# Sample tile of a hybrid layer: states read by 32-column groups, updated by 32-row groups, decays on GpSimd

### Which function is being tuned?

```python
def step(S, xs):                       # gated DeltaNet, S is 128 x 128 per sequence and head, 4 heads
    u_n, w_n, qk_n, qg_n, kd_n, gl_n = xs
    v_new = u_n - jnp.einsum('bhck,bhkv->bhcv', w_n, S)
    o_n = jnp.einsum('bhck,bhkv->bhcv', qg_n, S) + jnp.einsum('bhij,bhjv->bhiv', qk_n, v_new)
    S = S * gl_n[..., None, None] + jnp.einsum('bhck,bhcv->bhkv', kd_n, v_new)
    return S, o_n
...
def step(S, xs):                       # RWKV-7, S is 64 x 64 (value, key) per sequence and head, 8 heads
    r_t, d_t, k_t, v_t, kk_t, a_t = xs
    sa = jnp.einsum('bhvk,bhk->bhv', S, -kk_t)
    S = (S * d_t[:, :, None, :] + sa[..., None] * (kk_t * a_t)[:, :, None, :]
         + v_t[..., None] * k_t[:, :, None, :])
    return S, jnp.einsum('bhvk,bhk->bhv', S, r_t)
...
x = layernorm(alpha * x + (1 + gate1) * mix(gdn, rwkv))
x = layernorm(alpha * x + (1 + gate2) * moe(x * (1 + scale2) + shift2))   # 64 experts, top 8, and a shared one
```

### What does the change do?

Reads: four sequence pairs take 32 columns each. A mask by parity keeps one sequence of each pair, so a masked operand is two copies instead of eight, and a product takes a group of 32 weight columns into 32 rows of the bank: for each head and operand 2 x 4 products. VectorE makes the GDN masks during the inversion (`kqm`), GpSimd those of the RWKV read (`frm`). Updates: a product takes 32 rows (one sequence pair) of both operands, and the moving or the stationary one carries the parity mask (`vnm`, `vtm`, `spm`), which ScalarE applies as a scale per row. GpSimd multiplies the states by their decays, and the RWKV keys by them in advance, so that the RWKV sums are made in the bank: two updates and a product of the decayed state with the identity, with rows and columns as the store wants them. ScalarE copies the four banks out. The first two merge-gate loads are issued ahead of the RWKV store.

The tiles and the banks:

```diff
         hT = hx[:, 0:KC * T].rearrange("p (k t) -> p k t", k=KC)
-        seq_cols = hx[:, KC * T:4096].rearrange("p (s c) -> p s c", s=NSEQ)
+        col_par = hx[:, KC * T:KC * T + 2 * P].rearrange("p (a c) -> p a c", a=2)
+        sp = hx[:, KC * T + 2 * P:KC * T + 2 * P + 512]
...
         gb = Ot
-        vt, F3t, F4t, Zp, W1n, sp = [flat(xs, 512, 512 * i) for i in range(6)]
+        vt, F3t, F4t, Zp, W1n = [flat(xs, 512, 512 * i) for i in range(5)]
         Zraw = flat(ring, 4096, 8192).rearrange("p (s b v) -> p s b v", s=NSEQ, b=PAIRS)
-        sm = flat(ring, 4096, 8192).rearrange("p (a w s c) -> p a w s c", a=2, w=2, s=NSEQ)
+        kqm = flat(ring, 2048, 8192).rearrange("p (b a c) -> p b a c", b=8, a=2)
+        frm = flat(ring, 2048, 10240).rearrange("p (b a c) -> p b a c", b=8, a=2)
+        vnm = flat(ring, 1024, 8192).rearrange("p (a c) -> p a c", a=2)
+        spm = vnm
+        vtm = flat(ring, 1024, 9216).rearrange("p (a c) -> p a c", a=2)
...
-        def upd_bank(h, j):
-
-            return (6 if h % 2 == 0 else 2) + j
+        RT_BANK = [[7, 0, 1], [0, 2, 3]]
+        UPD_BANK, ZST_BANK = [1, 4, 6, 7], [1, 5, 6, 7]
+        ROW32 = [slice(32 * j, 32 * j + 32) for j in range(4)]
```

GpSimd: the parity masks once, then masks, decays and rescalings of the sample tile:

```diff
+            fill(col_par, 0.0)
+            by_par = col_par.rearrange("p a (j w x) -> p a j w x", w=2, x=LS)
+            for a in range(2):
+                fill(by_par[:, a, :, a, :], 1.0)
+            st.do(pool.tensor_tensor(row_par, seq_rows[:, 0:2], seq_rows[:, 2:4], ALU.add))
+            for i in (4, 6):
+                st.do(pool.tensor_tensor(row_par, row_par, seq_rows[:, i:i + 2], ALU.add))
...
             pool.wait_ge(S("proj_mm"), NP_MG)
             pool.wait_ge(S("ab_mm"), 1)
+            pool.wait_ge(S("z_turned"), 8)
+            pool.wait_ge(S("F_ready"), 1)
+            for w, src in enumerate((F1, rwp[:, 0:4, :])):
+                st.do(pool.tensor_tensor(frm[:, 4 * w:4 * w + 4],
+                                         src[:, :, tok(2)].unsqueeze(2).broadcast_to([P, 4, 2, P]),
+                                         col_par.unsqueeze(1).broadcast_to([P, 4, 2, P]), ALU.mult), "seq_prep")
+            pool.wait_ge(S("rw_mm"), HB)
+            for src in (F3, rwp[:, 4:8, :]):
+                v = src[:, :, tok(2)].rearrange("p b (s t) -> p b s t", s=NSEQ)
+                st.do(pool.tensor_tensor(v, v, e_seq[:, :, :].unsqueeze(3).broadcast_to([P, PAIRS, NSEQ, LS]),
+                                         ALU.mult), "seq_prep")
+            pool.wait_ge(S("seq_mm"), HA)
+            pool.wait_ge(S("decay_exp"), 1)
+            for h in range(HA):
+                st.do(pool.tensor_tensor(Ss[:, :, h, :], Ss[:, :, h, :],
+                                         eg[:, 8 + 8 * h:16 + 8 * h].unsqueeze(2).broadcast_to([P, NSEQ, P]),
+                                         ALU.mult), "seq_prep")
+            for b in range(PAIRS):
+                pool.wait_ge(S("seq_mm"), HA + b + 1)
+                st.do(pool.tensor_tensor(Zs[:, :, b, :], Zs[:, :, b, :],
+                                         e_seq[:, b, :].unsqueeze(2).broadcast_to([P, NSEQ, P]), ALU.mult), "seq_prep")
```

SyncE: the stores and the merge-gate loads:

```diff
-            sp_.wait_ge(S("seq_ev"), HA)
-            sp_.dma_start(gdn_s[0].rearrange("s h k v -> k s h v"), Ss).then_inc(S("out"), 16)
-            sp_.wait_ge(S("z_ev"), 16)
+            sp_.wait_ge(S("seq_ev"), 8)
+            sp_.dma_start(gdn_s[0].rearrange("s h k v -> k s h v"), Ss).then_inc(S("gdn_in"), 16)
+
+            def mg_load(i):
+                load(mg_w[i % 3], w_in_v[:, :, OFF_MERGE + 256 * i:OFF_MERGE + 256 * (i + 1)], f"ring{i % 3}")
+
+            sp_.wait_ge(S("z_upd"), 4)
+            mg_load(0)
+            mg_load(1)
+            sp_.wait_ge(S("zst_ev"), 4)
             for h in range(2):
                 for s in range(NSEQ):
                     sp_.dma_start(rwkv_s[0, s, h:HB:2].rearrange("b v k -> v b k"),
-                                  Zraw[64 * h:64 * h + 64, s, :, 64 * h:64 * h + 64]).then_inc(S("out"), 16)
-            n_out += 16 * 17
-            sp_.wait_ge(S("out"), n_out)
-
-            for i in range(8):
-                if i >= 3:
-                    sp_.wait_ge(S("proj_mm"), NP_MG + 2 * (i - 3) + 2)
-                load(mg_w[i % 3], w_in_v[:, :, OFF_MERGE + 256 * i:OFF_MERGE + 256 * (i + 1)], f"ring{i % 3}")
+                                  zst[64 * h:64 * h + 64, s, :, :]).then_inc(S("rwkv_in"), 16)
+            sp_.wait_ge(S("rwkv_in"), 16 * 32)
+            mg_load(2)
+            for i in range(3, 8):
+                sp_.wait_ge(S("proj_mm"), NP_MG + 2 * (i - 3) + 2)
+                mg_load(i)
```

ScalarE:

```diff
-                root(stat[:, 0, 0:4], 2 * q + 1)
+                if t == 2:
+                    act.wait_ge(S("vn"), 1)
+                    for a in range(2):
+                        f(vnm[:, a, :], vn, ACT.Copy, "seq_rhs", hold=False, scale=row_par[:, a:a + 1])
+                else:
+                    root(stat[:, 0, 0:4], 2 * q + 1)
                 mg(q, "av")
 
                 for i, dst in enumerate((vt, F3t, F4t)):
                     act.wait_ge(S("rt_t"), 3 * q + i + 1)
-                    f(dst, bank[[7, 0, 1][i]][:, :], ACT.Copy, "rtok", hold=False)
+                    f(dst, bank[RT_BANK[kind_of(t)][i]][:, :], ACT.Copy, "rtok", hold=False)
+                if t == 2:
+                    act.wait_ge(S("rtok"), 1)
+                    for a in range(2):
+                        f(vtm[:, a, :], vt, ACT.Copy, "seq_rhs", hold=False, scale=row_par[:, a:a + 1])
                 act.wait_ge(S("w1_mm"), q + 1)
...
-                f(W1n, bank[2][:, :], ACT.Copy, "w1n", hold=False, scale=-1.0)
+                f(Zp if t == 2 else W1n, bank[2][:, :], ACT.Copy, "w1n", hold=False, scale=-1.0)
+                if t == 2:
+                    root(stat[:, 0, 0:4], 2 * q + 1)
                 act.wait_ge(S("sp_mm"), q + 1)
-                act.wait_ge(S("gdn_done"), q + 1)
                 f(sp, bank[3][:, :], ACT.Copy, "sp", hold=False)
+                if t == 2:
+                    for a in range(2):
+                        f(spm[:, a, :], bank[3][:, :], ACT.Copy, "seq_rhs", hold=False, scale=row_par[:, a:a + 1])
                 mg(q, "ry")
-                if t < 2:
-                    root(stat[:, 1, 0:8], 2 * q + 2)
-                else:
-                    for i in range(8):
-                        if i == 4:
-                            root(stat[:, 1, 0:8], 2 * q + 2)
-                        act.wait_ge(S("z_turned"), 8 + i + 1)
-                        f(flat(ring, 512, 8192 + 512 * i), bank[i % 4][:, :], ACT.Copy, "z_ev", hold=False)
-            act.wait_ge(S("z_turned"), 17)
+                root(stat[:, 1, 0:8], 2 * q + 2)
+                if t == 2:
+                    for j in range(4):
+                        act.wait_ge(S("z_upd"), j + 1)
+                        f(zst[:, 2 * j:2 * j + 2].rearrange("p s b k -> p (s b k)"), bank[ZST_BANK[j]][:, :],
+                          ACT.Copy, "zst_ev", hold=False)
```

VectorE:

```diff
+            def add_update(r):
+                dve.wait_ge(S("seq_prep"), PREP_S + 2 * r + 2)
+                dve.wait_ge(S("seq_upd"), r + 1)
+                for j in range(4):
+                    sl = Ss[:, 2 * j:2 * j + 2, 2 * r:2 * r + 2, :]
+                    tt(sl, sl, bank[UPD_BANK[j]][:, :].rearrange("p (h s v) -> p s h v", h=2, s=2), ALU.add,
+                       "seq_ev", hold=False)
...
-
-                if t == 2:
-                    for h in range(HA):
-                        if h >= 2:
-                            dve.wait_ge(S("seq_mm"), h - 1)
-                        for w in range(2):
-                            src = qkv[:, 4 * (1 - w) + h, tok(2)]
-                            tt(sm[:, h % 2, w], src.unsqueeze(1).broadcast_to([P, NSEQ, P]), seq_cols[:, :, :],
-                               ALU.mult, "seq_in" if w else None, hold=False)
+                    if t == 2 and l in (1, 2):
+                        w = l - 1
+                        dve.wait_ge(S("z_turned"), 8)
+                        tt(kqm[:, 4 * w:4 * w + 4], qkv[:, 4 * w:4 * w + 4, tok(2)].unsqueeze(2).broadcast_to([P, 4, 2, P]),
+                           col_par.unsqueeze(1).broadcast_to([P, 4, 2, P]), ALU.mult, "seq_in", hold=False)
+
...
-                    def by_seq(h):
-                        if h >= 2:
-                            dve.wait_ge(S("seq_upd"), h - 1)
-                        tt(sm[:, h % 2, 0], vn[:, tok(h)].unsqueeze(1).broadcast_to([P, NSEQ, P]),
-                           over(seq_rows[:, :], P), ALU.mult, "seq_rhs", hold=False)
-
-                    by_seq(0)
-                    for h in range(4):
-                        if h < 3:
-                            by_seq(h + 1)
-                        tt(Ss[:, :, h, :], Ss[:, :, h, :], over(eg[:, 8 + 8 * h:16 + 8 * h], P), ALU.mult)
-                        dve.wait_ge(S("seq_upd"), h + 1)
-                        for j in range(2):
```

(192 more changed lines are left out.)

### Where does the old version spend its time?

How to read it: one execution, slowest core, us unless ns; L and a number is a source line. 1 busy time by engine, 2 the same in 40 slices (tenths; PEclk the granted TensorE clock), 3 DMA queues, 4 the chain that set the end, 5 groups by cost and what they waited for, 6 DMA issues and landing times. The chain is left out here.

```text
span 1520.7 us, 17921 instructions
## 1 busy us (share of the span) xinstructions
PE 1293.1 (85%) x7276; PEld 742.5 (49%) x7276; DVE 535.6 (35%) x1181; ACT 229.4 (15%) x449; POOL 112.9 (7%) x164
## 2 busy tenths in 40 slices
PE   4799999788674988987896999998898889888866
PEld 1445646368453865865444655443343334333322
DVE  0432367745745633633136412211211122111108
ACT  2122352211001021021000121111111111111100
POOL 6000000100000000000000011111111111111100
PEclk8899799879777998999997899999999999999988
DMA  9346610300103101002432478999999999999853
GB/s 331 135 175 229 232 56 0 71 19 2 56 0 105 37 28 56 30 1 90 149 153 105 188 292 317 351 424 424 418 405 404 397 423 406 391 380 390 335 230 159
DMA packets 94672, 319.26 MB, mean 210 GB/s; under 512 B 21270, under 2 KB 36202, under 8 KB 68860
## 3 DMA queue, kind: packets, MB, share of 16 engines
q1 hardware_dynamic: 80104, 290.10, 48.7%
q0 software_dynamic: 11520, 25.19, 4.3%
q10 hardware_dynamic: 2964, 2.80, 0.6%
HBM read 306.90 MB, written 27.92 MB: 220 GB/s over the span
## 5 line engine op out<-in xcount | busy, mean ns | idle before, releaser
L2110 PE MATMUL bank<-ring,MT 128*64 128x512 f32 (+1 forms) x608 | 207.5, 661 | 48.7 <-issue 48.7
L1565 PE MATMUL bank<-hx,ring 128*128 128x384 f32 x416 | 146.7, 517 | 6.8 <-DVE hx L941 5.8
L2110 PEld LDWEIGHTS bank<-ring,MT 128*64 128x64 f32 (+1 forms) x608 | 70.9, 163 | 165.5 <-issue 165.5
L1444 DVE SCALAR_TENSOR_TENSOR gate<-zs,slot_gate,bank 128x256 f32<-128x256 f32 x40 | 19.2, 481 | 325.6 <-ACT zs L911 325.6
L1565 PEld LDWEIGHTS bank<-hx,ring 128*128 128x128 f32 x416 | 84.0, 204 | 67.0 <-issue 10.8
L2110 PE MATMUL bank<-qr,MT 128*64 128x512 f32 (+1 forms) x208 | 102.3, 649 | 1.2 <-issue 1.2
L1688 PE MATMUL bank<-hx,ring 128*128 128x384 f32 x256 | 89.0, 507 | 9.9 <-DMA ring<-in_w_in_dram 9.9
L2095 PE MATMUL bank<-inv,qr 128*64 128x512 f32 (+1 forms) x304 | 94.9, 597 | 0.0
L2110 PE MATMUL bank<-hx,MT 128*128 128x512 f32 (+1 forms) x208 | 91.7, 594 | 0.0
L460 POOL DMA_INDIRECT MT<-h_rows,slot_ids x40 | 40.8, 1020 | 469.7 <-PE bank L2020 449.8
L2095 PE MATMUL bank<-qr 128*64 128x512 f32 (+1 forms) x208 | 72.9, 597 | 0.6 <-ACT qr L915 0.6
(11 more groups left out here) (405 smaller groups left out, 1823.7 us busy)
## 6 DMA issues: line engine op xcount, KB each, us to landing
ring<-in_we_gate_dram SPq DMA_DIRECT2D x38, 1024.0 KB, 13.1
ring<-in_we_up_dram SPq DMA_DIRECT2D x38, 1024.0 KB, 24.7
inv<-in_we_down_dram SPq DMA_DIRECT2D x38, 1024.0 KB, 23.0
qr<-in_we_down_dram SPq DMA_DIRECT2D x26, 1024.0 KB, 22.8
ring<-in_w_ada_dram SPq DMA_DIRECT2D x12, 2048.0 KB, 14.0
ring<-in_w_in_dram SPq DMA_DIRECT2D x7, 2048.0 KB, 8.9
qr<-in_we_gate_dram SPq DMA_DIRECT2D x13, 1024.0 KB, 15.4
qr<-in_we_up_dram SPq DMA_DIRECT2D x13, 1024.0 KB, 26.4
```

What stands on the lines that cost most here:

```text
L1444: V.scalar_tensor_tensor(out=act_t[:, j % 2, :], in0=sil[:, j % 2, :], scalar=slot_gate[:, j % 6:j % 6 + 1], in1=gu_bank(j)[:, DE:2 * DE], ...
L1565: last = mm(bank[4 + n % 4][:, 0:T], ring[:, u, k, tok(c)], hT[:, k, :], start=(k == 0), stop=(k == KC - 1))
L2110: last = mm(two(gu_bank(j)[rows, :]), hgT[:, j % 2, k, rows], gu_w[slot][:, :, k, :], start=(k == 0), stop=(k == KC - 1))
```

### How long did it take before?

| | us |
|---|---|
| time, median of 3 runs | 1523.81 (1521.62 to 1524.05) |
| time of the profiled execution | 1522.55 |
| span of its profile | 1520.7 |
| PE busy (85%) | 1293.1 |
| PE weight loads | 742.5 |
| DVE busy (35%) | 535.6 |
| ACT busy (15%) | 229.4 |
| POOL busy (7%) | 112.9 |

### What did the forecast say?

It took the kernel to be bounded by a serial TensorE-VectorE exchange over the sample tile, some 135 us with turns of waiting. 11 + 13 + 15 + 28 + 6 - 5 = 68 us off gave 1456 us, range 1436 to 1482.

### Did it help?

New time over old: 0.9493, so faster.

The changed kernel takes 1445.74 us (median; 1444.06 to 1447.70) beside 1522.76 us for the kernel before in the same rounds: a ratio of 0.9493 (0.9482 to 0.9505), or 77 us less.

The account below looks back on a forecast made before the run.

Parts of the forecast that it names:

- The GDN read, 11 us off: GDN read of the sample tile: 64 products with 32 weight columns replace 128 masked ones, 16.1 us becoming 2 to 8.
- Masks in the inversion, about 2 us: Triangular inversion: the mask making moves into it and costs about 2 us there, counted within the 5 us given back.
- The GDN update, 13: GDN update, 17 us of masks, scalings and additions: becomes eight short products and an addition overlapping the transposes, 13 us off.
- the RWKV read with its transposes, 15: RWKV read with transposes, 26 us: halves its products and no longer sits behind the square root, 15 us off.
- The RWKV update leaves VectorE, 28 us: RWKV update, rescaling and turning, 41 us: leave VectorE, 12 us of group norm remain beside some 200 small products, 28 off.
- Weights fetched ahead of the stores, 6 of 9.9 us: Next tile's merge gates: weights are fetched before the stores, so 6 us of the 9.9 us wait go.
- Copies and second update, 5 us back with the masks: Sample tile: added ScalarE copies and the second update, the mask making included, give 5 us of the gain back.
- GpSimd's decays in time: State updates: eight GpSimd decays of 1024 elements, about 2.7 us each, run behind the products and should finish in time.
- Later stages only start earlier: Stages after the sample tile: should only start earlier, at unchanged length.
- The feared slower end: Sample tile: small products run serially at full weight load, GpSimd's decays slow VectorE: about 1530 us; chance of slower 0.03.

### Why was the prediction right, and which terms were mis-sized?

The forecast was 68 us less, to 1456 us; it became 77 us less, to 1445.7 us, inside the range of 1436 to 1482.

**The main cause.** The gain arises before the next tile's first merge-gate product, which comes 79.2 us earlier; what follows the tile has nearly its old length (span 76.3 us shorter). The largest part, 49.9 us, are the two stretches in which the states are updated: 26.9 and 39.8 us became 7.1 and 9.7. In the kernel before VectorE was busy for 22.4 and 33.3 us of them, making eight-fold masked copies, scaling and adding, in turn with TensorE's 512-column products; in the changed kernel for 3.5 and 8.8 us. With this VectorE work cut to 8 columns in the kernel before, all else kept, it ran 16.9 us faster; of that its masks alone gave 6.5. With the group norm put behind the state sums in the changed kernel, it lost 7.3 us: that part is overlap, which the sums in the bank (TensorE adds the updates to the decayed state in its own output) allow because VectorE no longer takes part in them. The other 25 us or so of these 50 go with what the old scheme kept in both tests: the wide products (19.1 us busy for the RWKV update, 16.1 even without gaps), the masks of the RWKV read, the turning behind the update and the place of the square root. How they share it was not measured. By busy times most of it is TensorE's: with VectorE's work cut it was still busy for some 33 us of the two stretches, in the changed kernel for 14.9, so some 18 us; that is an estimate, not a test.

The next part, 23.5 us, are the two reads. There VectorE was not the limit: TensorE was busy for 34.7 of their 37.2 us, and for 11.9 in the changed kernel, as products of neighbouring 32-column groups overlap. With the products of the GDN read issued one group after the other the read took 14.6 us instead of 5.4 and the kernel 9.7 us more. The RWKV read was not tested so; its trace shows the same four starts in the time of one. A further 7.3 us is the shorter way from the gating to the first gate product, whose wait of 9.9 us for its weights is gone.

**Point by point.**

- *The GDN read, 11 us off:* right in size (18.5 to 7.3 us from the end of the inversion), in part by luck. Its count was wrong: the prediction read the 128 instructions as 128 products, which the change would halve. There are 64 products before and after, of two instructions each; an instruction costs 42 ns instead of 126 because neighbours in different 32-column groups overlap. The 5.4 us lay within the 2 to 8 us that the prediction had taken for half as many instructions, from the 36 ns of 64x64 tiles side by side. The same wrong halving stood in its term for the RWKV read. And the two engines did not take turns here, as it said of all its stretches: TensorE was busy for 16.1 us of the read without a gap.
- *Masks in the inversion, about 2 us:* 3.0. The two operations take 2.4 us, and the stretch ran at a granted clock of 0.76 instead of 0.90; how the two share the 3.0 us was not measured.
- *The GDN update, 13, and the RWKV read with its transposes, 15:* together 32.1 instead of 28. The read became 6.4 us long; the pieces before it (masks, decays, additions, the square root ahead of the copies of the transposes) left the path altogether.
- *The RWKV update leaves VectorE, 28 us:* 30.1: 39.8 us became 9.7, with the group norm beside some 200 products. The prediction left 12 us for the norm; it and the gating took some 8.
- *Weights fetched ahead of the stores, 6 of 9.9 us:* the term whose mechanism was mis-sized most. The wait vanished altogether, and the first gate product came 7.3 us sooner after the gating. But that is not what the order is worth: with the loads put back behind the stores the changed kernel took 14.8 us more, as TensorE then waited 13.5 us. The prediction priced the wait that was in the trace of before; in the shorter tile the stores, whose issue took 10.6 us, begin later against the next tile, 0.1 instead of 3.3 us ahead of its first product.
- *Copies and second update, 5 us back with the masks:* 1.9, the 3.0 us of the inversion less 1.1. Behind the RWKV read the output stretch did not grow at all (10.4 to 9.3 us); ScalarE had room.
- *GpSimd's decays in time:* right, 1.9 us each, and done before they are needed. With the decays back on VectorE the time was the same (ratio to the kernel before 0.9495 beside 0.9493): VectorE has waits that take the first four, and the last four held TensorE for 1.9 us, which does not show in the time. So the place of the decays is no part of the gain that could be measured; GpSimd's masks and its rescaling of the keys were not tested.
- *Later stages only start earlier:* nearly; 79.2 us at the first gate product are 76.4 us at the first expert product (812.8 instead of 889.2 us). At the output projection it was still 79.3; of the 2.9 us lost behind it, 1.2 are a longer wait for a load (2.1 instead of 0.9 us).

Together the terms that were taken off came to 81.1 us (11.2 for the GDN read, 32.1, 30.1, 7.3, and 0.4 for the stretch in which the new values are made) instead of 73, and 1.9 instead of 5 us came back: 79.2 us at the first gate product, where the prediction had 68. Most of the 11.2 us between them lie in the GDN update with the RWKV read (4.1), the RWKV update (2.1) and what came back (3.1).

The feared slower end, small products one after another at the old price, did not come near: with the products issued so that hardly any of them overlap, the read took 14.6 us, under its old 16.1, and the kernel was still some 67 us faster than before.

### What carries over to other kernels?

Where one engine makes masked copies for another, ask first whether the product can take a part of its array instead: here 32-column and 32-row groups with a parity mask made the eight-fold copies needless, and sums in the bank took the adding engine off the path, so that other work ran beside it. Issue products of different groups as neighbours: the same set in another order cost 9.7 us. And when a stage becomes shorter, price what stands behind it in the queues by its own length, not by the wait that the old trace shows.

### What did the runs show of the hardware?

- The same 128 instructions with 32 weight columns and 128 moving columns took 5.4 us with neighbours in different column groups and 14.6 us with neighbours in the same one: 42 and 114 ns each, a factor of 2.7. But the granted clock was 0.68 in the first and 0.88 in the second. At one level of the clock the factor is 4: at 0.50, four starts every 213 ns against one; at 1.00, four every 109 ns against one. The Trainium skill says in "TensorEngine Tiling (Array Packing)", Key Properties, that different tiles can load weights and multiply in parallel, and gives up to 4 times for dimensions of 32 in its Theoretical Speedup; the runs agree with the first and, at equal clock, reach the second.
- The order of issue decides: the overlap is between neighbours in the queue. The 32 instead of 128 weight columns by themselves change next to nothing (one start every 109 instead of 112 ns at a clock of 1.00).
- Each of these f32 products shows as two matmul instructions: 64 products in the program, x128 in the trace.
- GpSimd multiplied 128x1024 f32 elements in 1.9 us where VectorE took 1.22 to 1.25 for the same operation, a factor of 1.5. For the masks of the same size, with two operands repeated, it took 2.2 and 2.3 us against VectorE's 1.22, a factor of 1.8 to 1.9. The Trainium skill gives 1.96 for an f32 addition of 2048 elements ("GPSIMD Engine Reference", Elementwise — side-by-side cycle accounting); both measurements here are below it.
